# Three wide filter items: signal spectra as three half-precision products of a scaled, split signal

## The chip, the cores and the metric

One core of a Trainium2 chip (trn2). The metric is the device time of the kernel in microseconds, the median of several executions; a profile of one execution tells where it went. A change is judged against the time of the kernel before it.

## What is computed

A hybrid encoder layer over a prompt of 1024 tokens and a sample of 512, width 1024: an RMS norm, one wide input projection, dilated windowed attention in three groups, an order-2 Hyena branch with long convolutions, gates, branch projections, a merge, an output projection and a last norm. The change is inside the Hyena branch:

```python
def _long_conv(z, h_fwd, h_bwd, skip):
    length = z.shape[1]
    kcirc = jnp.concatenate([h_fwd, jnp.zeros((1, c), jnp.float32), h_bwd[:0:-1]], axis=0)
    spec = jnp.fft.rfft(zf, n=2 * length, axis=1) * jnp.fft.rfft(kcirc, axis=0)[None]
    y = jnp.fft.irfft(spec, n=2 * length, axis=1)[:, :length]
    return y + zf * skip.astype(jnp.float32)
...
    zz = hx1.astype(f32) * _long_conv(hv, filt[:, 0, 0], filt[:, 0, 1], skip[0])
    zz = hx2.astype(f32) * _long_conv(zz, filt[:, 1, 0], filt[:, 1, 1], skip[1])
```

Inputs and outputs are float32.

## The kernel before, in words

The kernel is written by engine: each of the five engines (TensorE `pe`, VectorE `dve`, ScalarE `act`, GpSimd `pool`, and SyncE `sp`, which only issues DMAs) has its own straight list of instructions, and semaphores order them. The order within an engine is fixed by the code; a wait holds up everything behind it on that engine.

**Stages.** Norm and projection of the Hyena inputs, attention, then the long convolutions (some 500 us, about 1260 to 1765 us in the profile), then gates, branches and the output. Elsewhere in the kernel large products are already sums of three half-precision products (a number is split into a high and a low f16 part; high by high, high by low, low by high are added in PSUM); so are the spectra of the filters (L1560). The spectra of the signals (L1551) and the inverse transforms (L1616) are f32 products.

**Items.** The convolutions are cut into 12 items (`ITEMS`, `NI`): items 0 to 7 belong to the prompt, items 8 to 11 (`wide(i)`, `WIDE0` = 8) to the sample. A wide item is one of two blocks of 512 channels (q = 0, 1) and one of two orders (o = 0, 1): 8 = (q 0, o 0), 9 = (1, 0), 10 = (0, 1), 11 = (1, 1). Item i + 2 of the second order takes the result of item i of the first.

**One wide item, on TensorE** (`order(i)`): "Z": for pairs p = 0 to 3 two spectrum units each (`signal_dft`, 8 units n = 0 to 7, each two f32 matmuls of 128x128 by 512 columns into one bank); "I" 0 and 1: inverse transforms (`inverse`, two banks each); "T": the transposes of the next item's signal (`to_time`); "I" 2 and 3; "N": the nine filter units of the next item (`filter_dft`, each six f16 matmuls of 512 columns). The transposes and the spectra use PSUM banks 4 to 7 (pairs 0 and 2 banks 4 and 5, pairs 1 and 3 banks 6 and 7), the inverse and the filter units banks 0 to 3 in turn. A unit waits until its bank is free again (`wait_reuse`).

**On VectorE** (`for i in range(NI)`): `product(i)` multiplies the spectra by the filter's (from PSUM; its last operation on a bank frees it), `time_butterfly(i + 1)` turns the transposes of the next item into the eight components of `signal` (L2360 to L2367), and `recombine(i, 0)` and `recombine(i, 1)` make the item's result out of the inverse copies (L2462 to L2488, 24 operations in all, every input in SBUF).

**On ScalarE**: `time_copy` (the upper half of the transposes), `inverse_copy` (PSUM to SBUF, frees the bank), `filter_copy` (the same for the filter units, scaled by `f_descale`, L1930 in wide items).

**On GpSimd**: `combine_wide` (L1272, L1273; two additions of 256 for each of 8 products; the product of n waits for the combination of n - 2, the inverse transforms for the combinations), and after an item of the second order a DMA that stores its result (L1306). SP's load of the signal of item i + 2 waits for that store.

**Splits elsewhere.** A weight block is split by a maximum on VectorE (L878), a maximum over partitions on GpSimd (`partition_all_reduce`, L885), a few one-element operations that make a power of two of it (`power_of_two`, L901, L903), a scaled copy to f16 on ScalarE (L897) and a subtraction on VectorE (L922). `ftab16` holds high and low halves of the transform tables for the filters (`KERNEL_TABS`). `chain` and `settle` let VectorE wait for its own earlier results.

Of the kernel before, what the change touches and what calls it, by code (L numbers as in the profile page):

```python
# [21 lines left out]
ALU = mybir.AluOpType  # L22
# [240 lines left out]
def build(nc, ins, cst, y_p, y_s):  # L263
# [9 lines left out]
    with ExitStack() as ctx:  # L273
# [110 lines left out]
        pq_late = [part(8 * FQ) for _ in range(2)]  # L384
        ZC_AT = BASE + HN_WORDS + 2 * KD * WC
# [566 lines left out]

        mt_maxed, mt_all, mt_scaled, mt_hi, mt_lo = (sem(n) for n in ("mt_maxed", "mt_all", "mt_scaled", "mt_hi", "mt_lo"))
# [198 lines left out]
        def _(pool):  # L1152
# [122 lines left out]

            def load_og(u):
                s, j = divmod(u, 4)
                pool.dma_start(ogt[u % 2], og_d[:, j, :, BANK * s:BANK * s + BANK].rearrange("g p c -> p g c")).then_inc(ld_og[u % 2], 16)
# [8 lines left out]
            for i in range(NI):  # L1287
                for p in range(4):
                    if wide(i):
                        combine_wide(i, 2 * p)  # L1290
                        combine_wide(i, 2 * p + 1)
                    else:
                        combine_long(i, p)
                s, q, o = ITEMS[i]
# [62 lines left out]
        def _(pe):  # L1357
# [233 lines left out]
            def signal_dft(i, p):  # L1591
                wait_free(pe, tt[i][0])
                for n in (2 * p, 2 * p + 1):
                    u = uz[i][n]
                    wait_reuse(pe, u)
                    out = ps[:, fbank(u), :]
                    if wide(i):
                        mm = spectrum(out, 0, p, n % 2, signal)
                    else:
                        for x in range(2):  # L1600
                            mm = spectrum(out[:, FQ * x:FQ * x + FQ], x, p, n % 2, signal[:, :, FQ * x:FQ * x + FQ])
                    mm.then_inc(bank_ready[fbank(u)], 1)
# [110 lines left out]
        def _(act):  # L1713
# [248 lines left out]

            def inverse_copy(i, blks):
# [3 lines left out]
                for x in blks:  # L1967
                    for h in range(2):
                        u = ui[i][2 * x + h]
                        wait_ready(act, u)  # L1970
                        act.activation(inverse_buffer(i, x, h), ps[:, fbank(u), :], ACT.Copy).then_inc(bank_free[fbank(u)], 1)  # L1971
# [4 lines left out]
            for i in range(NI):  # L1976
                for what, x in order(i):
# [4 lines left out]
                    elif what == "I":  # L1982
# [3 lines left out]
                        inverse_copy(i, (x,))  # L1986
                    elif what == "N":
                        filter_copy(i + 1, x)
# [96 lines left out]
        def _(dve):  # L2085
# [282 lines left out]

            def product_long(i, p):
# [162 lines left out]
            for i in range(NI):  # L2532
# [3 lines left out]
                if i == WIDE0 + 2:  # L2536
                    groups_share()
                if i + 1 < NI:
                    time_butterfly(i + 1)
                M0 = PREPARED  # L2540
# [222 lines left out]
```

## Time and profile before

| | us |
|---|---|
| median of 3 runs | 2533.53 (2532.88 to 2536.88) |
| profiled execution, its own time | 2530.31 |
| its span, first to last instruction | 2528.5 |
| PE busy | 2462.7 (97%) |
| DVE busy | 1570.7 (62%) |
| ACT busy | 922.4 (36%) |
| POOL busy | 473.4 (19%) |
| mean granted clock of TensorE | 0.995 of full speed |

1.8 us of the profiled execution's time lie around its span. PE is matmuls; their ends are modelled. A f32 matmul leaves two records. "Issue" is idle time in which an engine waited for nothing that the profile shows. Where two rows of a timeline overlap by a tenth of a microsecond, the second instruction was already under way in its engine while the first ended; the pitch from start to start is the cost of one.

### The profile page before, as it was taken

The numbers are of one execution on the slowest core, as the hardware profiler recorded it, in microseconds if no ns is written. First come the engines' busy times: TensorE is split into PE (matmuls) and PEld (weight loads), VectorE is DVE, ScalarE is ACT, GpSimd is POOL, SyncE is SP. The second block draws the span as 40 slices with busy tenths as digits, with TensorE's granted clock in tenths as the row PEclk, the third lists the DMA queues.
The fourth block names the chain that finished last, engine by engine and source line by source line (L and its number), as shares of the span: only waits on it lengthen the run. The fifth ranks groups of instructions, "written<-read, shape, count | busy, mean of one in ns | idle before, by whom it ended". The sixth has DMA issues, their size and how long they took to land. (4 is left out here: it accounts for less than half of the span.)

```text
span 2528.5 us, 35986 instructions
## 1 busy us (share of the span) xinstructions
PE 2462.7 (97%) x14208; PEld 1462.3 (58%) x14208; DVE 1570.7 (62%) x2519; ACT 922.4 (36%) x1735; POOL 473.4 (19%) x436
## 2 busy tenths in 40 slices
PE   6999999999999999999999999999999999999997
PEld 4444343456666656565788888656444444444586
DVE  6668887645656555563289999777574345433543
ACT  5332232245555565554533333222221123211231
POOL 0004555400000000000044444322220000000000
PEclk9999999999999999999999999999999999999999
DMA  5934554533534444442442534446763211011132
GB/s 176 329 119 153 199 196 165 185 113 121 185 138 155 151 154 164 143 168 79 193 189 84 190 127 152 170 167 187 204 165 106 78 51 49 27 40 35 42 101 84
DMA packets 158634, 349.78 MB, mean 138 GB/s; under 512 B 20957, under 2 KB 113513, under 8 KB 151428
## 3 DMA queue, kind: packets, MB, share of 16 engines
q1 hardware_dynamic: 137400, 238.71, 27.7%
q0 software_dynamic: 20816, 102.34, 11.6%
q10 hardware_dynamic: 252, 6.44, 0.8%
q8 instruction: 114, 1.87, 0.3%
q14 instruction: 52, 0.43, 0.1%
HBM read 224.01 MB, written 129.74 MB: 140 GB/s over the span
## 5 line engine op out<-in xcount | busy, mean ns | idle before, releaser
L1362 PE MATMUL ps<-mem 128*128 128x512 f16 (+1 forms) x9216 | 1720.6, 346 | 8.3 <-ACT mem L1850 3.7
L1362 PEld LDWEIGHTS ps<-mem 128*128 128x128 f16 x9216 | 900.9, 101 | 793.8 <-issue 57.6
L2290 DVE CUSTOM_DVE_ANT_0 mem<-ps,mem 128x256 f32<-128x256 f32 (+2 forms) x288 | 90.8, 353 | 258.2 <-PE ps L1496 256.6
L922 DVE SCALAR_TENSOR_TENSOR mem<-mem 128x2048 f16<-128x2048 f32 (+1 forms) x56 | 142.8, 2549 | 103.3 <-ACT mem L897 103.3
L885 POOL PARTITION_ALL_REDUCE mem<-mem x56 | 36.7, 657 | 873.9 <-DVE mem L878 832.5
L897 ACT ACTIVATE mem<-mem 128x2048 f16<-128x2048 f32 (+1 forms) x56 | 108.6, 1939 | 200.0 <-DVE mem L915 199.7
L1867 ACT ACTIVATE mem<-ps 128x512 f32<-128x512 f32 (+1 forms) x144 | 72.3, 502 | 292.4 <-PE ps L1509 292.4
L1616 PE MATMUL ps<-mem 128*128 128x256 f32 x768 | 171.5, 380 | 0.6 <-POOL mem L1263 0.2
L1551 PE MATMUL ps<-mem 128*128 128x256 f32 (+1 forms) x640 | 168.7, 422 | 0.0
L1616 PEld LDWEIGHTS ps<-mem 128*128 128x128 f32 x768 | 144.5, 190 | 24.2 <-issue 5.5
L2322 DVE TENSOR_TENSOR mem<-mem 128x1024 f16<-128x1024 f32 x96 | 117.2, 1221 | 49.2 <-ACT mem L1893 48.7
L1551 PEld LDWEIGHTS ps<-mem 128*128 128x128 f32 x640 | 120.4, 190 | 41.8 <-issue 28.7
L1971 ACT ACTIVATE mem<-ps 128x512 f32<-128x512 f32 x96 | 57.0, 597 | 232.7 <-PE ps L1616 232.7
L1560 PE MATMUL ps<-mem 128*128 128x256 f16 (+1 forms) x1032 | 139.6, 295 | 0.2 <-DMA mem<-c_fwd 0.2
L1744 ACT ACTIVATE mem<-ps,mem 128x512 f32<-128x512 f32 x72 | 49.1, 686 | 248.1 <-PE ps L1362 248.1
L2387 DVE TENSOR_TENSOR mem<-ps,mem 128x1024 f32<-128x1024 f32 x112 | 129.4, 1211 | 6.6 <-ACT mem L1952 5.9
L1859 ACT ACTIVATE mem<-mem 128x256 f32<-128x256 f32 (+1 forms) x288 | 129.3, 455 | 11.0 <-DVE mem L2290 10.8
L878 DVE TENSOR_REDUCE mem<-mem 128x1 f32<-128x2048 f32 (+1 forms) x56 | 123.2, 2202 | 1.1 <-DMA mem<-in_w_in 1.1
L1560 PEld LDWEIGHTS ps<-mem 128*128 128x128 f16 x1032 | 101.1, 98 | 36.9 <-DMA mem<-c_fwd 0.5
L1893 ACT ACTIVATE mem<-mem 128x1024 f16<-128x1024 f32 x96 | 101.3, 1055 | 10.4 <-DVE mem L2322 9.5
L2194 DVE SCALAR_TENSOR_TENSOR mem<-ps,mem 128x512 f32<-128x512 f32 x96 | 67.6, 740 | 56.2 <-PE ps L1446 40.2
L1258 POOL TENSOR_TENSOR mem<-mem 128x1024 f32<-128x1024 f32 x32 | 75.6, 2361 | 92.1 <-DVE mem L2387 92.1
(200 smaller groups left out, 2388.7 us busy)
## 6 DMA issues: line engine op xcount, KB each, us to landing
s_ks<-mem SPq DMA_DIRECT2D x96, 512.0 KB, 2.7
mem<-s_ks SPq DMA_DIRECT2D x23, 2048.0 KB, 7.8
mem<-in_w_in SPq DMA_DIRECT2D x42, 1024.0 KB, 6.7
s_sums<-mem POOLq DMA_DIRECT2D x24, 1024.0 KB, 4.4
mem<-s_sums SPq DMA_DIRECT2D x48, 512.0 KB, 4.0
s_uc<-mem POOLq DMA_DIRECT2D x24, 768.5 KB, 6.3
mem<-s_uc SPq DMA_DIRECT2D x18, 1024.0 KB, 5.7
mem<-s_og POOLq DMA_DIRECT2D x12, 768.0 KB, 5.7
```

The lines of the kernel that those rows point to most:

```text
L878: dve.tensor_reduce(amax[b % 3], raw_of(b).rearrange("p k c -> p (k c)"), AX.X, ALU.max, apply_absolute_value=True).then_inc(S["w_amax"], 1)
L897: act.activation(w_place(b)[:, 0, 0:chunks(b)], raw_of(b), ACT.Copy, scale=wscale[b % 3]).then_inc(S["w_hi"], 1)
L922: dve.scalar_tensor_tensor(w[:, 1], raw_of(b), wscale[b % 3], w[:, 0], ALU.mult, ALU.subtract).then_inc(S["w_lo"], 1)
L1362: mm = pe.matmul(out, lhs(a, k), rhs(b, k), start=(k == 0 and x == 0), stop=(k == kc - 1 and x == 2))
L1551: mm = pe.matmul(out, ftab[:, P * n:P * n + P], a[:, comp, :], start=(x == 0), stop=(x == len(terms) - 1))
L1560: mm = pe.matmul(out, ftab16[:, a, n, :], slab[:, xs, z, b, j, :], start=(y == 0 and v == 0), stop=(y == len(terms) - 1 and v == 2))
L1616: mm = pe.matmul(ps[:, fbank(u), FQ * lane + oc:FQ * lane + oc + w], yf[:, 2 * p + b, FQ * im + c:FQ * im + c + P], itab[:, INVW * half + ...
L1859: act.activation(lg[N % 2][:, x, 0:kw], lg[N % 2][:, x, 0:kw], ACT.Exp, scale=-1.0, bias=o[:, c:c + 1], accum_out=o[:, c + HH:c + HH + 1]) ...
L1893: act.activation(piece_part(p, z, 0), w, ACT.Copy).then_inc(S["p_hi"], 1)
L2290: op = dve.tensor_tensor_reduce(l[:, x, c0:c1], ps[:, 2 + N % 2, 2 * P * x + c0:2 * P * x + c1], bias[:, x], -1.0, -NEG, ALU.add, ALU.min, ...
L2322: dve.tensor_tensor(piece_part(p, z, 1), px_half(p, 1 - z), piece_part(p, z, 0), ALU.subtract).then_inc(S["p_lo"], 1)
L2387: op = dve.tensor_tensor(o.rearrange("p k a c -> p (k a) c"), z.unsqueeze(1).to_broadcast([P, 4, FQ]), k.rearrange("p k a c -> p (k a) c") ...
```

## The change

Items 8, 9 and 10 (`split_signal`) get their signal spectra in half precision. For each of them:

- VectorE takes the largest magnitude of the item's time signal (`signal_max`, 128x2048) ahead of the butterfly; GpSimd takes it over the partitions; VectorE makes a power of two of it, its reciprocal, and scales `signal` in place in two halves of 2048 elements (`signal_power`) behind the butterfly and ahead of `recombine`.
- ScalarE copies each half into the high f16 half of `signal16` (`signal_hi`), behind the last inverse copy and ahead of the filter copies of the next item.
- GpSimd subtracts (`signal_lo`): signal less high half, into the low half, two operations of 128x2048, behind the combinations of the item before.
- TensorE makes 7 of the 8 units out of two terms by three f16 matmuls of 512 columns; unit n = 1, whose tables have no f16 halves, stays f32 on the scaled signal.
- The inverse copies take a scale that undoes the power of two.

`signal16` lies where two buffers of the long items were (`pq_late`).

```diff
+        signal16 = halves(mem[:, top[0] - 16 * FQ:top[0]], 8, 2 * FQ)
...
+        z_scaled, z_hi, z_lo = (sem(n) for n in ("z_scaled", "z_hi", "z_lo"))
+        z_amax, z_all = b_amax[0], b_all_max[0]
+        z_scale, z_descale = b_scale[0:2], b_descale[0:2]
+
+        def split_signal(i):
+
+            return wide(i) and i < NI - 1
+
+        def nth(i):
+            return i - WIDE0
...
+            def signal_lo(i):
+                pool.wait_ge(S["f_maxed"], nth(i) + 4)
+                pool.partition_all_reduce(z_all, z_amax, P, bass.bass_isa.ReduceOp.max).then_inc(S["f_alled"], 1)
+                for h in range(2):
+                    c = slice(4 * h, 4 * h + 4)
+                    pool.wait_ge(z_hi, 2 * nth(i) + h + 1)
+                    nc.gpsimd.tensor_tensor(signal16[:, 1, c, :], signal[:, c, :], signal16[:, 0, c, :], ALU.subtract).then_inc(z_lo, 1)
+
...
+                if i + 1 < NI and split_signal(i + 1):
+                    signal_lo(i + 1)
                 s, q, o = ITEMS[i]
...
-                    if wide(i):
+                    if split_signal(i) and n != 1:
+                        pe.wait_ge(z_lo, 2 * nth(i) + 1 + p // 2)
+                        terms = TABS[0]["pairs"][p][n % 2]
+                        for y, (comp, _, tab) in enumerate(terms):
+                            k = KERNEL_TABS.index((0, tab))
+                            for v, (a, b) in enumerate(((0, 0), (0, 1), (1, 0))):
+                                mm = pe.matmul(out, ftab16[:, a, k, :], signal16[:, b, comp, :],
+                                               start=(y == 0 and v == 0), stop=(y == len(terms) - 1 and v == 2))
+                    elif wide(i):
                         mm = spectrum(out, 0, p, n % 2, signal)
...
+            def signal_hi(i):
+
+                if i == WIDE0:
+                    act.wait_ge(S["f_y"], PR0[WIDE0])
+                for h in range(2):
+                    act.wait_ge(z_scaled, 2 * nth(i) + h + 1)
+                    act.activation(signal16[:, 0, 4 * h:4 * h + 4, :], signal[:, 4 * h:4 * h + 4, :], ACT.Copy).then_inc(z_hi, 1)
+
...
-                        act.activation(inverse_buffer(i, x, h), ps[:, fbank(u), :], ACT.Copy).then_inc(bank_free[fbank(u)], 1)
+                        act.activation(inverse_buffer(i, x, h), ps[:, fbank(u), :], ACT.Copy,
+                                       scale=z_descale[i % 2] if split_signal(i) else 1.0).then_inc(bank_free[fbank(u)], 1)
...
                         inverse_copy(i, (x,))
+                        if i + 1 < NI and x == 3 and split_signal(i + 1):
+                            signal_hi(i + 1)
...
+            def signal_max(i):
+
+                q, o = ITEMS[i][1:]
+                if o == 0:
+                    dve.wait_ge(ld_zc[q % 2], 16 * zc_uses(i))
+                else:
+                    dve.wait_ge(S["f_post"], 2 * (i - 1))
+                dve.tensor_reduce(z_amax, zc[q % 2].rearrange("p c t -> p (c t)"), AX.X, ALU.max, apply_absolute_value=True).then_inc(S["f_maxed"], 1)
+
+            def signal_power(i):
+
+                x = i % 2
+                dve.wait_ge(S["f_alled"], nth(i) + 2)
+                power_of_two(dve, chain, settle, z_descale[x], z_all, 2.0 ** -12)
+                chain(dve.reciprocal(z_scale[x], z_descale[x]))
+                settle()
+                for h in range(2):
+                    c = signal[:, 4 * h:4 * h + 4, :]
+                    dve.tensor_scalar(c, c, z_scale[x], None, ALU.mult).then_inc(z_scaled, 1)
+
...
+                if i + 1 < NI and split_signal(i + 1):
+                    signal_max(i + 1)
                 if i + 1 < NI:
                     time_butterfly(i + 1)
+                if i + 1 < NI and split_signal(i + 1):
+                    signal_power(i + 1)
```

## Rows read from the trace of the kernel before

**Rows 1.** Timeline of PE: start us, us, line, shape, instructions in one run.

```profile
1625.68 7.07 PE L1616 MATMUL ps<-mem 128*128 128x256 f32 x32
...
1641.24 11.82 PE L1560 MATMUL ps<-mem 128*128 128x512 f16 x54
1652.90 13.90 PE L1551 MATMUL ps<-mem 128*128 128x512 f32 x32
1666.63 7.07 PE L1616 MATMUL ps<-mem 128*128 128x256 f32 x32
```

**Rows 2.** Groups of PE by line and shape, whole span: busy us, mean ns, idle.

```profile
L1551 PE MATMUL ps<-mem 128*128 128x512 f32 x128 | 55.6, 592 | 0.0
L1560 PE MATMUL ps<-mem 128*128 128x512 f16 x216 | 47.3, 379 | 0.0
```

**Rows 3.** Groups of DVE by line and shape, whole span.

```profile
L878 DVE TENSOR_REDUCE mem<-mem 128x1 f32<-128x2048 f32 x52 | 118.4, 2278 | 1.1 <-DMA mem<-in_w_in 1.1
...
L901 DVE TENSOR_SCALAR mem<-mem 128x1 int32<-128x1 int32 x68 | 10.0, 147 | 7.0 <-POOL mem L885 6.2 <-POOL mem L1158 0.5 <-POOL mem L1348 0.2
...
L2126 DVE TENSOR_SCALAR mem<-mem 128x1024 f32<-128x1024 f32 x12 | 8.2, 749 | 0.1
```

**Rows 4.** Timeline of DVE; in brackets the idle time before and who ended it.

```profile
1594.43 1.23 DVE L2360 TENSOR_TENSOR mem<-ps,mem 128x1024 f32<-128x1024 f32 x1 [0.46 <-ACT mem L1961]
...
1635.77 1.23 DVE L2360 TENSOR_TENSOR mem<-ps,mem 128x1024 f32<-128x1024 f32 x1 [8.00 <-ACT mem L1961]
...
1640.63 0.68 DVE L2462 TENSOR_TENSOR mem<-mem 128x512 f32<-128x512 f32 x1
...
1651.83 1.29 DVE L2488 TENSOR_TENSOR mem<-mem 128x512 f32<-128x512 f32 x2
```

**Rows 5.** Timeline of POOL, where it changes between additions and all-reduces.

```profile
248.09 2.65 POOL L1176 TENSOR_TENSOR mem<-mem 128x1024 f32<-128x1024 f32 x1 [7.86 <-issue]
...
1595.34 1.28 POOL L1263 TENSOR_TENSOR mem<-mem 128x512 f32<-128x512 f32 x1
...
1758.37 0.72 POOL L885 PARTITION_ALL_REDUCE mem<-mem  x2 [6.08 <-issue]
```

**Rows 6.** Groups of POOL by line and shape, whole span.

```profile
L1258 POOL TENSOR_TENSOR mem<-mem 128x1024 f32<-128x1024 f32 x32 | 75.6, 2361 | 92.1 <-DVE mem L2387 92.1
L1177 POOL TENSOR_TENSOR mem<-mem 128x1024 f32<-128x1024 f32 x24 | 70.3, 2928 | 0.0
...
L1272 POOL TENSOR_TENSOR mem<-mem 128x256 f32<-128x256 f32 x32 | 23.5, 734 | 69.9 <-DVE mem L2419 62.3 <-DVE mem L2421 7.6
...
L1163 POOL COPY mem<-mem 128x1024 f16<-128x1024 f16 x1 | 1.1, 1097 | 0.0
```

**Rows 7.** ACT: one group by line and shape, and two rows of its timeline.

```profile
L897 ACT ACTIVATE mem<-mem 128x2048 f16<-128x2048 f32 x52 | 104.0, 2000 | 183.6 <-DVE mem L915 183.4 <-PE ps L1362 0.2
...
1639.78 0.60 ACT L1971 ACTIVATE mem<-ps 128x512 f32<-128x512 f32 x1 [1.19 <-PE ps L1616]
...
1642.82 0.69 ACT L1930 ACTIVATE mem<-ps,mem 128x512 f32<-128x512 f32 x1 [0.78 <-PE ps L1560]
```

**Rows 8.** Timelines of POOL and DVE, around 230 us.

```profile
229.83 2.36 POOL L1177 TENSOR_TENSOR mem<-mem 128x1024 f32<-128x1024 f32 x1
...
227.87 5.95 DVE L2249 SCALAR_TENSOR_TENSOR mem<-mem 128x1537 f32<-128x1537 f32 x1
233.85 1.82 DVE L2252 SCALAR_TENSOR_TENSOR mem<-mem 128x1537 f32<-128x1537 f32 x1
```

**Rows 9.** PE's timeline; windows: stretch, us, busy (count) by engine, PEclk, DMA share, GB/s.

```profile
25.93 6.93 PE L1362 MATMUL ps<-mem 128*128 128x512 f16 x24 [2.86 <-DVE mem L922]
...
25.00:30.00 5.00, 4.07 (x12) 1.58 (x13) 3.54 (x6) 4.94 (x10) 0.00 (x0) 0.66 1.07 326
```

**Rows 10.** DMA issues: queue, count, KB each, median us from issue to landing.

```profile
mem<-s_uc SPq DMA_DIRECT2D x18, 1024.0 KB, 5.7
...
s_hy<-mem POOLq DMA_DIRECT2D x6, 1024.0 KB, 8.5
```

## The prediction

> **What bounds the kernel now.** The page comes first: TensorE is busy almost throughout, and the chain that ended last leads along it, so a change is worth what it does to TensorE's time, including the gaps it opens there. Next the timeline of TensorE over the wide filter items, where no row has a gap in front of it: in item 9 the filter units (L1560) start at 1641.24, the signal spectra (L1551) at 1652.90, the inverse transforms (L1616) at 1666.63, and the last at 1625.68 in item 8 [rows 1], so the items repeat every 40.95 us and item 8's filter units start at 1600.29. So a filter unit takes (1652.90 - 1641.24) / 9 = 1.296 us and a spectrum unit 13.73 / 8 = 1.716 us. Then the queues of the other three engines in the same stretch: they have slack, and the question is how much, since the change hands them new work between the transposes and the spectra.
>
> **PE, the gain.** 7 of an item's 8 spectrum units turn from two f32 products of 512 columns into six half-precision ones, the very shape of a filter unit. By groups: 64 f32 matmuls (two records each) in 55.6 us are 0.87 us each, 216 f16 ones in 47.3 us are 0.219 [rows 2]. By the pitches, 1.716 - 1.296 = 0.42 us a unit, 2.94 us an item, 8.8 us for items 8, 9 and 10. The unit n = 1 keeps f32.
>
> **DVE, before the spectra.** signal_max is a reduction of 2048 elements, 2.28 us [rows 3]. In items 9 and 10 it stands in the 8.00 us of idle ahead of the butterfly [rows 4], so it costs nothing; if that cover went, 2.28 us each. For item 8 there are only 0.46 us: the products end at 1593.97, the maximum at 1596.25, and the butterfly (4.86 us, from 1635.77 to 1640.63 in item 9 [rows 4]) at 1601.1. signal_power adds three operations on one element (0.15 us each with their waits 0.55) and two scalings of 2048 f32. The nearest scaling takes 0.749 us for 1024 [rows 3], which bounds one between 1.22 us (fixed cost kept, rate kept) and 1.50 (twice the row); I take 1.22. The two together with the small ones shift recombine by 3.0 us.
>
> **POOL.** The all-reduce is of another kind than its adds, and a change of kind costs: 6.08 us of idle marked issue ahead of the all-reduce after the last combine at 1752.29, and 7.86 us ahead of the first add after one [rows 5]. In items 9 and 10 both fit, the second just: the last combine trails the last spectrum unit (1625.68) by some 4 us, two products and two combines of 1.4 us, so the all-reduce is done at 1636, ahead of the butterfly's end, and POOL can add again at 1643.9, half a microsecond before ScalarE has rounded the first half. In item 8 they don't: the last combine ends at 1596.62 [rows 5], so the maximum over partitions is there at 1603.1, 2 us after the butterfly, and POOL can add again at 1611.0. signal_lo is two subtractions of 2048. 1024 elements take 2.36 us and 256 take 0.73 [rows 6], 2.12 ns an element; so one takes 4.53 us. An f16 operand has no such row: the copy of 1024 f16 in 1.10 us gives 2.2 us from below, the slowed adds of 2.93 us [rows 6] give 5.9 from above. I take 4.53, as the same operation's own rate. The Trainium skill, GPSIMD Engine Reference, section on elementwise cycle accounting, gives 4497 ns for a tensor_tensor of 2048 f32; by that figure the sum below would be 0.2 us lower.
>
> **ScalarE.** signal_hi is two copies of 2048 into f16, 2.0 us each [rows 7], queued ahead of the nine filter copies. The fifth filter unit reuses the bank of the first, so TensorE waits for the first copy (0.69 us [rows 7]). Item 9: butterfly 1640.65, first half scaled 1642.4, rounded 1644.4 and 1646.4, first copy done 1647.3 instead of 1643.5; the fifth unit would start at 1646.4, so it waits 0.9 us. Item 8: 1603.1 + 0.55 + 1.22 + 4.0 + 0.7 = 1609.6 against 1605.5, a wait of 4.1. The scale now given to the inverse copies I cost at nothing: each follows an idle time of over a microsecond; without that, 0.09 us each, the difference between a scaled copy and a plain one [rows 7].
>
> **The port, the heart of the matter.** A DVE operation with both inputs in SBUF does not run beside a POOL add. The same scalar_tensor_tensor of 1537 takes 1.82 us at 233.85 with POOL idle and 5.95 us at 227.87, where POOL ran two adds, the second from 229.83 to 232.19: it waited for both [rows 8]. The Trainium skill, SBUF — State Buffer, section "Who interferes with whom", says that such a DVE instruction and a GpSimd instruction that reads SBUF lock each other out for a whole instruction, and that issue order decides who blocks. By that rule, the trace agrees. Without such blocking the sum would be that of rival 1.
> All of recombine (24 operations from 1640.63 to 1653.1, [rows 4]) has both inputs in SBUF, and signal_lo falls right on it. So recombine ends 2 x 4.53 = 9.1 us later, besides the 3.0, and behind it in the DVE queue stand the products of the next item, which free banks 4 to 7 for TensorE's third and fourth pairs. A pair's products are four operations of 512 or their like; two such take 1.29 us [rows 4], so a pair 2.65 with its waits.
> - Item 9, in the old frame: recombine 1643.65 to 1665.2; pair 0 free at 1667.9. TensorE ends the filter units at 1653.8 and pairs 0 and 1 (3 x 1.296 + 1.716) at 1659.4, then stands 8.5 us. Pair 2 to 1670.5, pair 3 (products and combines go at 2.8 a pair) to 1673.4, against 1666.63: 6.8 us later, gain included. Item 10 the same.
> - Item 8: recombine starts at 1606.0, ends at 1627.6, pair 0 free at 1630.2; TensorE, through with pair 1 at 1621.7, stands 8.5 us and ends the spectra at 1635.7 against 1625.68: 10.0 us later.
> Item 11 is not split; the shift is passed on whole, as TensorE has no gap further on that it could fill.
> **TensorE's clock.** Gaps this long are new. The nearest row: near the start, after a gap of 2.86 us with a longer one shortly before it, 24 f16 matmuls took 6.93 us at a granted clock of 0.66 for the stretch, partly the lower of the two levels (1.2 and 2.4 GHz) [rows 9], against 24 x 0.219 = 5.3: 1.6 us. Bounds: nothing, or pair 2 wholly at the lower level, 2.6 us. I take the row, less 0.2 that pair 3 waits anyway: 1.4 us an item, 4.2 in all.
>
> **SP and queues.** POOL's store of item 7's result now stands behind signal_lo(8) and the late recombine: at 1627.7. SP's load of item 9's signal waits for it; with 8.5 us for the store and 5.7 for the load [rows 10] it lands at 1641.9, and the transposes want it at 1642.7. Covered by a hair; if not, a microsecond or two, once. The stores and loads of the other items keep their margins.
>
> **Sum.** 10.0 + 6.8 + 6.8 + 4.2 = 27.8 us over the profiled execution's 2530.31, so 2558.1. The median of the runs shown is 2533.53, 3.2 above that; on it the forecast is 2561.3. About 0.2% (5.1 us) is what a measurement of this kernel can tell from no change.
>
> **Rivals.**
> 1. The port does not bite: the subtractions and recombine run side by side, or POOL is served in DVE's short gaps. Then pair 0 is free before TensorE asks, and what is left is -8.8 + 4.1 + 0.9 + 0.9 = -2.9: 2530.6, no change by the bound. The mechanism decides at recombine: an item 9 breaks even at 2.7 us of blocking out of 9.1 (0.6 of slack and 2.0 of gain kept). For it: these operations are short (0.35 to 0.6 us) and no row shows POOL beside a row of such. Against it: the long overlaps in the trace [rows 8]. 0.10.
> 2. POOL is the one that waits, until recombine is over. Then the first subtraction of item 9 ends at 1660.7, TensorE waits 6.9 us ahead of pair 0 instead, and the spectra end at 1671.5, 4.9 late; item 8 ends at 1634.0, 8.3 late. 18.1 + 4.2 = 22.3: 2555.8. Near the forecast from another place. 0.15.
> 3. The subtraction is dearer with an f16 operand and result: 5.9 us each adds 2.7 an item, 8 in all, 2569.5. 0.12.
> 4. It is cheaper, 2.2 us: 4.6 x 3 less and hardly a clock loss, 2544 to 2547. 0.13.
> The forecast itself: 0.50.
>
> **Range and chances.** 2542 to 2577: it takes in rivals 2, 3 and 4 and both ends of the clock; rival 1 and a POOL twice as slow stay out. Slower comes from the forecast and rivals 2, 3, 4 (0.90, of which I take 0.03 off for errors of size that nearly cancel), no change from rival 1, faster from a rival 1 in which item 8's waits are smaller too: 0.03.
>
> **What would show it.** Right: six f16 matmuls of 0.216 us in a spectrum unit; single operations of recombine (L2462 to L2488) of some 5 us where they took 0.69; on TensorE one gap of about 8 us ahead of the third pair in items 8, 9, 10, released by DVE's products, and waits of 4 and 1 us ahead of the fifth filter unit, released by ScalarE; a granted clock below 1.00 behind the gaps; on POOL about 6 us of issue ahead of each of three new all-reduces. Wrong: recombine in 12.5 us with POOL's subtractions beside it; a gap ahead of pair 0 released by POOL (rival 2); subtractions far from 4.5 us.

## The result and the profile after

The changed kernel took 2559.73 us (median; 2555.39 to 2562.18) against 2533.20 us for the kernel before beside it, a ratio of 1.0103 [1.0088, 1.0117]. In a second set it was 2557.24 against 2533.15, 1.0095 [1.0079, 1.0110]. It is slower by 24 to 27 us; the forecast was 2561.3 in a range of 2542 to 2577.

The profiled execution took 2560.06 us with a span of 2558.3 at a mean granted clock of 0.988; before it was 2530.31, 2528.5 and 0.995.

PE's timeline of the kernel after, items 8 to 10 (start us, us; in brackets the idle time before and who ended it), in answer to [rows 1]:

```profile
1587.36 7.07 PE L1646 MATMUL ps<-mem 128*128 128x256 f32 x32
...
1604.85 5.34 PE L1582 MATMUL ps<-mem 128*128 128x512 f16 x24
1613.67 8.34 PE L1582 MATMUL ps<-mem 128*128 128x512 f16 x30 [3.48 <-ACT mem L1960]
1621.85 1.46 PE L1625 MATMUL ps<-mem 128*128 128x512 f16 x6
1623.14 1.88 PE L1573 MATMUL ps<-mem 128*128 128x512 f32 x4
1624.86 2.75 PE L1625 MATMUL ps<-mem 128*128 128x512 f16 x12
1632.56 6.72 PE L1625 MATMUL ps<-mem 128*128 128x512 f16 x24 [4.95 <-DVE mem L2471]
1639.12 7.07 PE L1646 MATMUL ps<-mem 128*128 128x256 f32 x32
...
1660.31 6.65 PE L1582 MATMUL ps<-mem 128*128 128x512 f16 x30 [0.28 <-ACT mem L1960]
...
1679.32 7.23 PE L1625 MATMUL ps<-mem 128*128 128x512 f16 x24 [6.76 <-DVE mem L2471]
1686.38 7.07 PE L1646 MATMUL ps<-mem 128*128 128x256 f32 x32
...
1726.58 7.49 PE L1625 MATMUL ps<-mem 128*128 128x512 f16 x24 [6.77 <-DVE mem L2471]
1733.91 7.07 PE L1646 MATMUL ps<-mem 128*128 128x256 f32 x32
```

L1625 are the split spectra, L1573 the units left in f32, L1582 the filter units, L1646 the inverse transforms. TensorE had no gap here before. Now it waits ahead of the fifth filter unit, for ScalarE, and ahead of the third pair of spectra, for the products of VectorE (L2471). From one item's inverse transforms to the next one's it takes 51.76, 47.26 and 47.53 us (1587.36, 1639.12, 1686.38, 1733.91), where the trace of before has 42.85 and then 40.95 twice: 21.8 us more over the three.

Next the timeline of VectorE in item 8 of the kernel after, one recombine (L2523 to L2549) of the two, in answer to [rows 4]:

```profile
1610.35 0.69 DVE L2523 TENSOR_TENSOR mem<-mem 128x512 f32<-128x512 f32 x1
...
1614.35 0.42 DVE L2535 TENSOR_TENSOR mem<-mem 128x256 f32<-128x256 f32 x1
1614.81 4.23 DVE L2537 TENSOR_TENSOR mem<-mem 128x256 f32<-128x256 f32 x1
1619.07 5.05 DVE L2549 TENSOR_TENSOR mem<-mem 128x512 f32<-128x512 f32 x2
1624.21 0.69 DVE L2523 TENSOR_TENSOR mem<-mem 128x512 f32<-128x512 f32 x1
```

and that of POOL, the all-reduce (L1290) and the two subtractions (L1294), in answer to [rows 5]:

```profile
1606.97 0.38 POOL L1290 PARTITION_ALL_REDUCE mem<-mem  x1 [5.79 <-issue]
1614.70 8.27 POOL L1294 TENSOR_TENSOR mem<-mem 128x2048 f16<-128x2048 f32 x2 [7.36 <-issue]
```

The subtractions run from 1614.70 to 1622.97. In just that stretch an addition of 256 columns takes 4.23 us instead of 0.42, and two products of 512 take 5.05 instead of 1.29: 3.8 us lost on each, 7.6 together. The two recombines take 20.1 us (1610.35 to 1630.42) where they took 12.5, and the same in item 9. One instruction of VectorE is held for each instruction of POOL (in item 9 they are L2530 and L2531, for 4.17 and 4.29 us); the others run at their old lengths.

Windows of 5 us of the kernel after (us, busy time and count by engine, PEclk, DMA share, GB/s):

```profile
1615.00:1620.00 5.00, 5.00 (x17) 1.96 (x16) 4.97 (x2) 2.21 (x4) 5.00 (x2) 0.67 0.77 262
1620.00:1625.00 5.00, 5.00 (x21) 2.23 (x20) 4.91 (x4) 1.52 (x3) 2.97 (x1) 1.00 0.38 161
...
1630.00:1635.00 5.00, 2.44 (x6) 0.89 (x7) 4.56 (x10) 0.00 (x0) 3.86 (x6) 0.70 0.75 209
```

The granted clock is 0.67 in the window that starts soon behind the first gap and 0.70 in the one in which the second gap ends: part of each of these two ran at the lower of the two levels (1.2 and 2.4 GHz). Between them it is 1.00. The 30 filter matmuls behind the first gap took 8.34 us; in item 9, behind 0.28 us, they took 6.65.

### The profile page after: what moved, and what is told of

Same layout as the page of the kernel before. It is cut to its first block and busy times, and to the rows that moved or that the text cites. A ratio compares the mean times of both kernels' runs of the same rounds, so it can differ in the third digit from the quotient of the medians.

```text
span 2558.3 us, 36125 instructions
## 1 busy us (share of the span) xinstructions
PE 2467.2 (96%) x14250; PEld 1461.3 (57%) x14250; DVE 1614.9 (63%) x2537; ACT 935.1 (37%) x1741; POOL 501.3 (20%) x445
## 5 line engine op out<-in xcount | busy, mean ns | idle before, releaser
L1646 PE MATMUL ps<-mem 128*128 128x256 f32 x768 | 171.4, 380 | 0.7 <-POOL mem L1275 0.2
L1646 PEld LDWEIGHTS ps<-mem 128*128 128x128 f32 x768 | 144.5, 190 | 23.2 <-issue 4.1
L1582 PE MATMUL ps<-mem 128*128 128x256 f16 (+1 forms) x1032 | 142.2, 298 | 4.0 <-ACT mem L1960 4.0
L1573 PE MATMUL ps<-mem 128*128 128x256 f32 (+1 forms) x556 | 132.7, 396 | 0.0
L1582 PEld LDWEIGHTS ps<-mem 128*128 128x128 f16 x1032 | 101.7, 99 | 42.8 <-ACT mem L1960 5.5
L1573 PEld LDWEIGHTS ps<-mem 128*128 128x128 f32 x556 | 104.4, 190 | 21.8 <-issue 8.6
L2009 ACT ACTIVATE mem<-ps 128x512 f32<-128x512 f32 x72 | 42.7, 598 | 166.5 <-PE ps L1646 166.5
```

Source lines behind the costliest of these rows:

```text
L1573: mm = pe.matmul(out, ftab[:, P * n:P * n + P], a[:, comp, :], start=(x == 0), stop=(x == len(terms) - 1))
L1582: mm = pe.matmul(out, ftab16[:, a, n, :], slab[:, xs, z, b, j, :], start=(y == 0 and v == 0), stop=(y == len(terms) - 1 and v == 2))
L1646: mm = pe.matmul(ps[:, fbank(u), FQ * lane + oc:FQ * lane + oc + w], yf[:, 2 * p + b, FQ * im + c:FQ * im + c + P], itab[:, INVW * half + ...
```

## The experiments

Each kernel was timed beside the kernel before. Those of experiments 1 to 4 leave the low half of the signal, or a part of it, out of the result; they are there for their time alone. Two columns show each one's effect: what the three items take more than before in its profiled execution (inverse transforms to inverse transforms, as above), and the difference of the medians.

| kernel | item 8 | item 9 | item 10 | against before's 124.75 | medians |
|---|---|---|---|---|---|
| after | 51.76 | 47.26 | 47.53 | +21.8 | +26.5 |
| after, again | 51.59 | 47.24 | 47.57 | +21.7 | +24.1 |
| small subtraction | 43.73 | 38.45 | 38.44 | -4.1 | -1.7 |
| zero fills | 52.08 | 44.62 | 45.72 | +17.7 | +19.3 |
| small subtraction, then fills | 45.68 | 38.45 | 38.44 | -2.2 | -2.8 |
| rounding late | 51.59 | 47.16 | 47.58 | +21.6 | +24.0 |
| fixed scale | 50.52 | 47.56 | 47.67 | +21.0 | +18.7 |
| fixed scale, again | 50.62 | 47.62 | 47.71 | +21.2 | +23.6 |
| half of the subtraction | 47.16 | 43.20 | 42.01 | +7.6 | +7.3 |
| subtraction on VectorE | 47.54 | 43.61 | 43.67 | +10.1 | +11.9 |
| version on VectorE alone | 41.10 | 39.29 | 39.30 | -5.1 | -3.9 |

The two columns differ by up to 5 us. Much of that lies in single executions: the inverse transforms of item 8 start anywhere from 1582.83 us (before) to 1590.55 in these traces, though all that comes earlier is the same in each, and from item 11's to the end it is 780.0 to 783.4 us. The medians have a spread between sets as well: the kernel with the fixed scale gave +18.7 and +23.6, while its items gave +21.0 and +21.2. So differences of 2 or 3 us between kernels are read from the items here, not from the medians.

**The theory**: GpSimd's subtractions read SBUF with two inputs, and VectorE's recombine is held while they run. **Rivals**: the subtractions' result is what is late, wherever it is made; the all-reduce and GpSimd's changes of kind cost; the rounding on ScalarE costs; the three products cost TensorE more than thought.

**1. The subtraction made small.**

```
- tensor_tensor(signal16[:, 1, c, :], signal[:, c, :], signal16[:, 0, c, :], subtract)
+ tensor_tensor(signal16[:, 1, c, 0:8], signal[:, c, 0:8], signal16[:, 0, c, 0:8], subtract)
- pe.matmul(out, ftab16[:, a, k, :], signal16[:, b, comp, :], ...)
+ pe.matmul(out, ftab16[:, a, k, :], signal16[:, 0, comp, :], ...)
```

> As the changed kernel, but each of POOL's subtractions covers 8 of 512 columns, and TensorE reads the high half in place of the low one (the low half is left out of the result, the number and shape of the matmuls are the same). Theory (port): VectorE's recombine goes back from 20.1 us to 12.5 in each item, the gap ahead of the third pair vanishes, and of item 8 there stays the wait for ScalarE of 3.5 us and its slower clock: item 8 +2.2, items 9 and 10 -2.7 each, in all -3 against the kernel before: 2528 to 2533. Rival (the added steps in the queues, maximum, scaling, rounding and changes of POOL's kind of work, make the cost, not the overlap): 2550 or more.

Measured: 2532.32 us (2527.63 to 2535.66), ratio 0.9988 [0.9979, 0.9998]. PE's timeline of this kernel, item 8:

```profile
1617.01 6.65 PE L1582 MATMUL ps<-mem 128*128 128x512 f16 x30 [3.66 <-ACT mem L1960]
...
1626.51 7.93 PE L1625 MATMUL ps<-mem 128*128 128x512 f16 x36
```

The gap ahead of the third pair is gone: all 36 matmuls of the last three pairs stand in one row. The wait for ScalarE is still there. So all else that the change adds (maximum, all-reduce, scaling, rounding, scaled copies) is paid for by TensorE's gain, and the loss comes from the subtractions: 21.8 + 4.1 = 25.9 us by the items. Some 1.7 of these are another thing: the 30 matmuls behind the wait kept their full clock here (6.65 us for 8.34). In experiment 3, where they did not, it is 24.0. Whether by their reads, their length or their result, this run doesn't tell.

**2. Writes instead of reads.** Three zero fills of each low half in place of the subtraction: POOL is as busy as before, but reads nothing.

```
- tensor_tensor(signal16[:, 1, c, :], signal[:, c, :], signal16[:, 0, c, :], subtract).then_inc(z_lo, 1)
+ for rep in range(3):
+     ...
+     pool.memset(signal16[:, 1, c, :], 0.0).then_inc(z_lo, 1)
```

> As the changed kernel, but in place of each subtraction POOL fills the low half with zeros three times over (an operation that writes SBUF and reads nothing; the low half is left out of the result). POOL is then busy beside recombine for several microseconds without reading. Theory (it is POOL's reads that shut out an operation of VectorE with two inputs in SBUF): recombine 12.5 us although POOL works beside it, 2528 to 2535. Rival (any work of POOL on SBUF beside it blocks VectorE): recombine longer by about as long as the fills run, 2545 or more if they run 2 us each or longer.

The lines left out here, and in experiment 3, make each fill wait for the one before it; TensorE's counts of `z_lo` are fitted to them.

Measured: 2553.4 us (2550.22 to 2556.55), ratio 1.0075 [1.0060, 1.0090]. The time missed what the theory expected, and the trace says why. POOL's timeline of this kernel, item 8:

```profile
1613.68 11.00 POOL L1297 MEMSET mem<- 128x2048 f16 x6 [3.96 <-ACT mem L2002]
1625.53 0.90 POOL L1331 DMA_DIRECT2D s_hy<-mem  x1 [0.85 <-DVE mem L2552]
1634.04 0.71 POOL L1284 TENSOR_TENSOR mem<-mem 128x256 f32<-128x256 f32 x1 [7.61 <-issue]
```

its VectorE:

```profile
1612.73 0.68 DVE L2526 TENSOR_TENSOR mem<-mem 128x512 f32<-128x512 f32 x1
...
1617.17 0.42 DVE L2540 TENSOR_TENSOR mem<-mem 128x256 f32<-128x256 f32 x1
1617.63 1.30 DVE L2552 TENSOR_TENSOR mem<-mem 128x512 f32<-128x512 f32 x2
```

and its PE:

```profile
1627.23 5.34 PE L1628 MATMUL ps<-mem 128*128 128x512 f16 x24
1637.62 4.33 PE L1628 MATMUL ps<-mem 128*128 128x512 f16 x12 [5.04 <-issue]
```

The fills run from 1613.68 to 1624.68, over nearly all of the recombine, and every one of its operations keeps its length: it takes 12.5 us again (1612.73 to 1625.23), and nothing waits ahead of the third pair. But a fill doesn't bring POOL back from the all-reduce's kind of instruction. The 7.61 us of issue, hidden ahead of the subtractions in the changed kernel, now stand ahead of the first combination, of which some 5.8 are its delay (VectorE's products for it were there at 1628.2); VectorE's next products wait for the combinations and TensorE for the products, ahead of the fourth pair. The trace also has records called MODIFY_POOL_CONFIG at each change of kind. In the changed kernel those behind the all-reduce stand at the first subtraction (1607.3 us), here at the first combination (1626.5). The wait has moved, from another cause.

**3. The same with POOL brought back first.** A subtraction of 8 columns, then two fills.

```
+ tensor_tensor(signal16[:, 1, c, 0:8], signal[:, c, 0:8], signal16[:, 0, c, 0:8], subtract).then_inc(z_lo, 1)
+ for rep in range(2):
+     ...
+     pool.memset(signal16[:, 1, c, :], 0.0).then_inc(z_lo, 1)
```

> As e2_lo_write_only, whose 2553 us hid two things: recombine took 12.5 us beside 11 us of fills, but POOL changed its kind of work back only at the first combination, and TensorE stood 5 us for that. Here each half has a subtraction of 8 columns first, as in e1_lo_small, and then two fills (some 4.1 us a half, as long as the real subtraction; the low half is left out of the result). Theory (only reads of POOL shut VectorE out): the change back happens early, recombine stays 12.5 us, the gap ahead of the third pair goes: 2528 to 2535, as e1_lo_small. Rival (POOL's being busy that long costs by itself, as work that the combinations queue behind): 2545 or more.

Measured: 2531.38 us (2527.67 to 2536.08), ratio 0.9990 [0.9981, 0.9999]. PE's timeline of this kernel, item 8:

```profile
1610.68 8.34 PE L1585 MATMUL ps<-mem 128*128 128x512 f16 x30 [3.92 <-ACT mem L1963]
...
1621.87 7.93 PE L1628 MATMUL ps<-mem 128*128 128x512 f16 x36
```

Again no gap ahead of the third or fourth pair. Experiments 2 and 3 differ in one small instruction in place of one fill, and by 22 us (19.9 by the items): what a change of POOL's kind costs in the wrong place. And POOL's work in itself doesn't hold VectorE: what a subtraction does and a fill doesn't is to read, and that is what is left as the cause. An instruction of POOL that reads without being an addition or a subtraction was not tried. The Trainium skill, SBUF — State Buffer, section "Who interferes with whom", makes this very difference, between GpSimd instructions that read SBUF and those that only write it. By that rule, the trace agrees.

**4. Half of the subtraction.** Half of the columns of each low half; the edit is that of experiment 1 with FQ in place of 8.

> As e1_lo_small, but each subtraction covers half of the columns (TensorE reads the high half in place of the low one, so the low half is left out of the result). Theory (VectorE stands still as long as POOL's subtractions run): recombine 16.3 us in place of 20.1 and 12.5, the gaps ahead of the third pair 3 us in items 9 and 10 and about 1 in item 8, the clock falling less: half way, 2543 to 2549. Rival (a threshold, or a share of the port rather than a lock: operations slowed but not stopped): outside of that, and single operations of recombine lengthened alike instead of two that take some 2.5 us each.

Measured: 2541.53 us (2538.81 to 2544.38), ratio 1.0028 [1.0017, 1.0040], just below the range. POOL's timeline of this kernel, item 8:

```profile
1610.94 4.60 POOL L1294 TENSOR_TENSOR mem<-mem 128x1024 f16<-128x1024 f32 x2 [7.08 <-issue]
```

and its VectorE:

```profile
1611.33 2.23 DVE L2537 TENSOR_TENSOR mem<-mem 128x256 f32<-128x256 f32 x1
1613.59 3.10 DVE L2549 TENSOR_TENSOR mem<-mem 128x512 f32<-128x512 f32 x2
```

The same two instructions of VectorE are held, now for (2.23 - 0.42) + (3.10 - 1.29) = 3.6 us instead of 7.6. What is lost goes by the length of POOL's instructions, not by their number. The time falls by more than those 4.0 us an item: ahead of the third pair TensorE waits 1.11, 2.90 and 3.01 us, and with the shorter gaps less is lost to the clock: from the third pair to the inverse transforms it takes 5.58, 6.86 and 5.57 us, where the changed kernel has 6.56, 7.06 and 7.33.

**5. The rounding behind five filter copies.** ScalarE's queue reordered: five filter copies, then the two roundings, then the rest.

```
- if i + 1 < NI and x == 3 and split_signal(i + 1):
-     signal_hi(i + 1)
...
+ filter_copy(i + 1, range(0, 5))
+ signal_hi(i + 1)
+ filter_copy(i + 1, range(5, len(x)))
```

> As the changed kernel, but ScalarE rounds the signal after the copies of the first five filter units and not before them. Theory (VectorE's queue sets the end of an item, TensorE's wait for ScalarE ahead of the fifth filter unit lies in its shadow): that wait of 3.5 us in item 8 goes, but the gap ahead of the third pair, or one ahead of the first that POOL ends, grows by as much: within 2 us of the changed kernel, 2556 to 2562. Rival (the waits add up): 3.5 + 0.3 + 0.3 and the slower clock behind them come back, 5 to 6 us less, 2554 or less.

Measured: 2558.04 us (2554.45 to 2559.84), ratio 1.0091 [1.0076, 1.0106]. PE's timeline of this kernel, item 8:

```profile
1616.45 1.45 PE L1625 MATMUL ps<-mem 128*128 128x512 f16 x6 [2.19 <-POOL mem L1294]
...
1630.10 6.63 PE L1625 MATMUL ps<-mem 128*128 128x512 f16 x24 [7.89 <-DVE mem L2473]
```

The wait in the filter units is gone (all 54 matmuls stand in one row of 11.82 us), a wait for the low half has come ahead of pair 0, and the gap ahead of the third pair has grown from 4.95 to 7.89. In items 9 and 10 it is 3.27 and 4.97 us, with 2.2 ahead of pair 0. The items take the same in sum: the third pair comes when VectorE comes to it, and what TensorE waits for earlier comes off that gap.

**6. No all-reduce.** The scale is fixed, and a fill of one column stands in for the all-reduce, so neither it nor a change of kind is left. (A first form, with a copy of the maximum in place of the fill, gave no time.)

```
- pool.partition_all_reduce(z_all, z_amax, P, max).then_inc(S["f_alled"], 1)
+ pool.memset(z_all, 4096.0).then_inc(S["f_alled"], 1)
```

> As the changed kernel, but POOL writes a constant in place of the maximum over the partitions, so it never changes its kind of work in the three items (the scale is then fixed at 1). Theory: only item 8 waits for it, 1.8 us on VectorE ahead of the scaling, so 1 to 3 us less than the changed kernel, 2556 to 2559. Rival (the two changes of kind, some 6 and 7 us each, are what an item pays): 12 us less or more, 2548 or below.

Measured: 2552.87 us (2552.08 to 2554.70), ratio 1.0074 [1.0060, 1.0088]: between the two expectations. The trace sides with the first. Its items are worth only 0.8 us less than the changed kernel's. The wait ahead of the fifth filter unit has fallen from 3.48 to 1.58 us and its matmuls ran at full clock, but the gap ahead of the third pair has grown, from 4.95 to 6.83. So the two kernels were run again, together:

> The changed kernel again, as a control beside the next two. If it gives 2555 to 2562 us as in its first four runs, differences of some us between kernels of the first two sets stand on their own; if it comes out near 2553 instead, the 7 us between it and the kernel with the fixed scale were one chip against another. Theory: its median is 2556 to 2560.

> The kernel with the fixed scale and no all-reduce again. Its three items took 21.0 us more than those of the kernel before, the changed kernel's 21.8 us. Theory: the all-reduce, its changes of kind and the wait that they lengthen are worth 1 to 2 us, so it stands 1 to 3 us below the changed kernel of the same set (2554 to 2558). Rival: they are worth 7 us, and it stands at 2553 or below with the changed kernel at 2560.

Measured: 2557.24 us (2557.19 to 2558.26) for the changed kernel and 2556.73 (2552.12 to 2559.67) for the one with the fixed scale, ratios 1.0095 [1.0079, 1.0110] and 1.0090 [1.0077, 1.0103]. The difference is 0.5 us, less than the 1 to 3 expected: the 7 us between different sets were not the all-reduce's. It and the changes of kind cost next to nothing where they stand now.

**7. The subtraction moved to VectorE**, between its two recombines; POOL keeps 8 columns of it, as in experiment 1, which bring it back.

```
...
  recombine(i, 0)
...
+ dve.wait_ge(z_lo, 4 * nth(i + 1) + 2)
+ for c in (slice(0, 4), slice(4, 8)):
+     dve.tensor_tensor(signal16[:, 1, c, 8:], signal[:, c, 8:], signal16[:, 0, c, 8:], subtract).then_inc(z_lo, 1)
  recombine(i, 1)
```

> The whole change, but GpSimd subtracts only 8 columns of each low half (which also brings it back to its own kind of code early), and VectorE subtracts the rest, between its two recombines. Nothing is left out. Theory (GpSimd's reads block VectorE for 7.6 us an item): the recombines take 12.5 us again; VectorE has two subtractions of 1.7 to 2.3 us each instead, so the products come 3.4 to 4.6 us later than without them, some 4 to 5 us earlier than in the changed kernel. The third pair's wait of 5.0, 6.8 and 6.8 us becomes 2 to 3 us in each item, and 2539 to 2546 us come out. Rival (the wait is one for the low halves wherever they are made): the first or third pair waits for the subtraction itself, and the time stays over 2550 us.

Measured: 2545.09 us (2542.91 to 2546.41), ratio 1.0044 [1.0032, 1.0057]. VectorE's timeline of this kernel, item 8:

```profile
1616.15 0.42 DVE L2537 TENSOR_TENSOR mem<-mem 128x256 f32<-128x256 f32 x1
1616.61 1.29 DVE L2549 TENSOR_TENSOR mem<-mem 128x512 f32<-128x512 f32 x2
1617.82 4.42 DVE L2614 TENSOR_TENSOR mem<-mem 128x2016 f16<-128x2016 f32 x2
1622.16 0.68 DVE L2523 TENSOR_TENSOR mem<-mem 128x512 f32<-128x512 f32 x1
```

and its PE, items 8 and 9:

```profile
1630.49 2.75 PE L1625 MATMUL ps<-mem 128*128 128x512 f16 x12 [1.53 <-DVE mem L2471]
...
1672.83 7.03 PE L1625 MATMUL ps<-mem 128*128 128x512 f16 x24 [3.33 <-DVE mem L2471]
```

This is the whole change with nothing taken away, and 12 us faster than with the subtraction on POOL. VectorE does the two in 4.42 us itself, less than the 7.6 that it lost to POOL's doing them. The rival that only the result is late falls with it: the gap is shorter by 3.4 us in each item, as VectorE's queue is.

**8. A version without maximum and scaling.** Two things still lengthen VectorE's queue in experiment 7: 4.42 us of subtractions, and 3.0 for the power of two and the scaling. This version, which was run before experiment 7, takes the second away and a part of the first: no maximum, no all-reduce, no scale; three pairs split and the fourth left in f32 (its low half isn't needed); subtractions on VectorE, between its two recombines; ScalarE rounds straight behind the butterfly. The edit, shortened:

```
- if split_signal(i) and n != 1:
+ if split_signal(i) and n != 1 and p < 3:
...
- signal_max(i + 1); signal_power(i + 1); signal_lo(i + 1)
+ for h, c in enumerate((slice(0, 4), slice(4, 6))):
+     dve.tensor_tensor(signal16[:, 1, c, :], signal[:, c, :], signal16[:, 0, c, :], subtract)
```

> A version that may beat both: no maximum, no scaling (the signal is split as it is), the high halves on ScalarE right behind the butterfly, the low halves on VectorE between the two halves of recombine (2.3 and 1.2 us), pairs 0 to 2 split and pair 3 left in f32; POOL does nothing new. Worked out from the profile: 5 units x 0.42 us gained, 0.7 us of waiting for VectorE, 1.4 us an item, 4.2 in all: 2527 to 2532, by 0.1 to 0.2% below the kernel before. Rival (VectorE's queue has no slack at all: the 3.5 us count in full): 3 x 1.4 more than before, 2537 or above.

Measured: 2530.32 us (2526.76 to 2532.22, 11 runs), ratio 0.9985 [0.9976, 0.9994]. PE's timeline of this version, items 8 and 9:

```profile
1601.75 11.82 PE L1572 MATMUL ps<-mem 128*128 128x512 f16 x54
...
1616.42 5.34 PE L1615 MATMUL ps<-mem 128*128 128x512 f16 x24
1621.87 3.67 PE L1563 MATMUL ps<-mem 128*128 128x512 f32 x8
...
1661.17 3.67 PE L1563 MATMUL ps<-mem 128*128 128x512 f32 x8 [0.21 <-DVE mem L2460]
```

No wait in item 8, and 0.2 us in items 9 and 10. It keeps 5 units' gain an item, 3 x 5 x 0.42 = 6.3 us; the items give 5.1 and the medians 3.9. It is the fastest of the kernels that leave nothing of the result out: by the differences from the kernel before, 28 to 30 us ahead of the changed kernel, and 3.9 ahead of the one before, which is within the 0.2% named in the prediction. Its price is the scale: it fits signals whose halves lie well in f16's range as they are, and it was tried on one input only.

## Why the prediction was right, and where its terms were off

The sign, the cause and the place were those forecast, and the sum came within 2 us of both the profiled execution (2558.1 against 2560.06) and the median (2561.3 against 2559.73). Term by term that is partly luck: the items took 21.8 us more and not 27.8, and what made up for it lies outside them. By the items' rows:

| term, three items | forecast | measured |
|---|---|---|
| gain of TensorE | -8.8 | -8.9 |
| filter units (waits for ScalarE) | +5.9 | +6.2 |
| gap ahead of the third pair | +25.5 | +18.5 |
| clock behind it, fourth pair | +5.2 | +5.9 |
| sum | +27.8 | +21.8 |

- **The gain** holds: in experiment 3 item 9's spectra run from 1657.31 to 1668.09, 10.78 us for 13.73, which is 2.95 us an item against 2.94.
- **The filter units.** Item 8's wait was forecast at 4.1 and is 3.48, those of items 9 and 10 at 0.9 each and are 0.28. The rounding takes 1.85 us instead of 2.0, and by its own rows the 0.9 should have been 0.7 (1646.4 + 0.69 = 1647.1, not 1647.3). But the step left out the clock: behind the 3.48 us the 30 matmuls took 1.7 us longer. Errors of both signs, and the sum within 0.3.
- **The scaling** was taken at 1.22 us, which the rows don't give (with the 0.147 us of a one-element operation as its fixed cost it would be 1.35). Two took 2.48 us, and the shift of recombine was 2.97 for 3.0.
- **The subtraction** is right in its mean, 4557 ns where 4.53 was taken from POOL's f32 additions, and rivals 3 and 4, dearer and cheaper, fall:

```profile
L1294 POOL TENSOR_TENSOR mem<-mem 128x2048 f16<-128x2048 f32 x6 | 27.2, 4557 | 22.9 <-ACT mem L1999 15.5 <-issue 7.4
```

But the mean hides two lengths. In item 8 the two subtractions take 4.05 and 4.24 us. In items 9 and 10 the first takes 5.06 and 5.50 and the second 4.25. Here are L1294 in item 9, its shortest, median and longest in ns, and VectorE's timeline there:

```profile
L1294 POOL TENSOR_TENSOR mem<-mem x2: 4247/4651/5055, 1658.4 to 1663.4; 128x2048 f16<-128x2048 f32 x2
```

```profile
1658.84 0.69 DVE L2528 TENSOR_TENSOR mem<-mem 128x512 f32<-128x512 f32 x1
1659.56 4.17 DVE L2530 TENSOR_TENSOR mem<-mem 128x256 f32<-128x256 f32 x1
```

L2528, with both inputs in SBUF, starts 0.44 us after the subtraction and still takes 0.69. The hold begins with L2530, and from there to the end of the subtractions it is 8.11 us, the same in item 10 and 8.16 in item 8. So the surplus looks like POOL's own wait for VectorE, and a subtraction by itself like 4.1 us: 4.53 came out by luck. No run was made for this reading.
- **The port** is the step that was mis-sized. Its mechanism stands, by experiments 1, 3, 4 and 7, but 9.1 us of blocking an item are 7.6. Some 0.9 of the difference is the length just named (8.1 to 8.2 us for 9.1). The rest is about the held operations' own 0.42 us each, which fall inside the stretch: in item 9 the two run from 1659.56 to 1667.95, 8.39 us, and lose 7.55. A pair's products took 2.14 us (recombine's end at 1630.42, third pair at 1632.56) for the 2.65 taken. In item 8 TensorE also came 1.3 us later to the third pair, by its clock. From 8.5 us that leaves 5.2 in item 8, where 4.95 were measured, and 6.5 in the others, where it was 6.8.
- **The clock** cost 1.6, 2.0 and 2.3 us behind the third pair's gap, waits of the fourth pair included, near the 1.4 and 0.3 forecast.
- **POOL's changes of kind** were costed at nothing, and experiment 6 agrees (0.5 to 0.8 us). In items 9 and 10 the rounding covers them, as forecast. In item 8 it does not (the first half was rounded 3.5 us before POOL subtracted), but in experiment 6, where the subtractions of item 8 started 5.3 us sooner within the item and at once behind the rounding, they held recombine as long (7.7 us). Experiment 2 shows what they cost where that cover is gone. The change back was sized at 7.86 us and took 7.36.
- **Rival 1** (the port does not bite) was given 2530.6; with the blocking taken away, experiments 1 and 3 gave 2532.3 and 2531.4. Its number was right and its condition isn't met. **Rival 2** (POOL waits until recombine is over) falls: pair 0 of the changed kernel never waited for POOL, whose own wait, by the reading above, was some 1.4 us at most.
- **Outside the items.** The profiled execution is 8.0 us longer than its items make it: 4.5 ahead of item 8's inverse transforms and 3.4 behind item 11's start. The second trace has 5.2 and 0.1. I hold these for the spread of single executions, as they are as large with kernels at 2532 us (7.7 and 0.4 in experiment 1). The medians, at 24.1 and 26.5 us, still leave 2 to 5 us above the items' 21.7, and with one trace of the kernel before this stays open. By the items alone the forecast was 6 us too high.
- **The signal of item 9** by DMA was forecast to be covered by a hair. VectorE's maximum did wait 1.89 us for it, inside idle time, as the row of the kernel after shows:

```profile
1643.69 2.29 DVE L2417 TENSOR_REDUCE mem<-mem 128x1 f32<-128x2048 f32 x1 [1.89 <-DMA mem<-s_uc]
1649.21 1.23 DVE L2401 TENSOR_TENSOR mem<-ps,mem 128x1024 f32<-128x1024 f32 x1 [3.23 <-ACT mem L1991]
```

## What to carry to other kernels

Before work is handed to an idle GpSimd, see what VectorE does at that moment: if its operations have both inputs in SBUF and the critical path stands behind it, a GpSimd subtraction or addition is nearly as good as put in VectorE's own queue. Here 8.3 us of it cost VectorE 7.6, and VectorE does the same work in 4.4. The gain on TensorE was 9 us, and the 8.3 us of "free" work an item cost 24 to 26 over the three. Bring GpSimd back from an all-reduce with a small instruction of its own kind while nobody waits for it.

## What the runs showed of the hardware that was not expected

- POOL's fills hold VectorE in nothing: 11.00 us of them ran beside a recombine of unchanged 12.5 us, while 8.27 us of subtractions lengthened it by 7.6.
- A fill does not change POOL's kind: after the all-reduce the fills started after 3.96 us of waiting for ScalarE, and the 7.61 us of issue stood behind them, ahead of the next addition.
- VectorE's short operations are not all slowed: one is held through each of POOL's instructions, and the rest keep 0.42 and 0.69 us, even one that starts, by the records, 0.44 us after POOL's subtraction.
- The clock does not go by the gap alone. Behind gaps of 3.48 to 3.92 us ahead of the fifth filter unit the 30 matmuls took 8.2 to 8.3 us in six traces, and in experiment 1, with 3.66 us, 6.65. Windows of experiment 1's kernel around that gap, then of experiment 7's:

```profile
1610.00:1615.00 5.00, 3.35 (x16) 1.32 (x14) 4.18 (x8) 2.33 (x2) 0.38 (x1) 1.00 0.00 0
1615.00:1620.00 5.00, 2.99 (x14) 1.39 (x15) 4.77 (x11) 4.45 (x7) 0.94 (x2) 1.00 0.24 46
```

```profile
1610.00:1615.00 5.00, 1.37 (x7) 0.40 (x5) 4.95 (x8) 4.31 (x4) 0.00 (x0) 1.00 0.00 0
1615.00:1620.00 5.00, 4.97 (x16) 1.91 (x17) 4.91 (x8) 2.88 (x5) 0.83 (x2) 0.66 0.30 66
```

TensorE's instructions are the same there and the gap is 3.66 us in both: one stayed at full clock, the other fell to 0.66 in the window behind the gap. The gaps of experiment 4's kernel say the same: behind 2.90 us the third and fourth pair took 6.86 us, behind 3.01 us 5.57. What else decides is not shown, so the clock's term can only be forecast with a spread.
